# Bias rows made on all 128 partitions, and the first norm applied to token rows by a matmul with a scaled identity

## What was changed

The four bias rows are made on all 128 partitions: VectorE repeats the bias table 128 times along the columns, four matmuls (one per head, after dq) give each row on every partition, ScalarE copies them out, and the write to scratch takes 6.4 KB from each partition. The input norm of layer 0 takes the sum of squares on token rows (ScalarE, with an accumulator), scales an identity by the inverse root of each token, and multiplies the token rows with it, which transposes and norms in one; ScalarE and VectorE take the high and low parts straight from PSUM. The plain transposes that make `hT` move behind the dv projection. The weight loads no longer wait for x, the identity and the small vectors.

```diff
@@ def general_tasks():
-    order = [("vec",), ("rel",)] + [("xT", c) for c in range(DC)]
+    order = [("vec",)] + [("u0", c) for c in range(DC)]
     for l in (0, 1):
-        order.append(("ssq", 2 * l))
-        order += [("proj", l, s, j) for s in ORDER1 for j in range(JC)]
+        if l == 1:
+            order.append(("ssq", 2))
+        for s in ORDER1:
+            order += [("proj", l, s, j) for j in range(JC)]
+            if l == 0 and s == "dq":
+                order += [("rel", h) for h in range(HEADS)]
+            if l == 0 and s == "dv":
+                order += [("xT", c) for c in range(DC)]
...
-        scratch = nc.dram_tensor("bias_rows", [HEADS, P, RELW], F32, kind="Internal")
+        scratch = nc.dram_tensor("bias_rows", [P, HEADS * RELW], F32, kind="Internal")
...
-        RELROW = tile(7)[0:HEADS, 0:RELW]
+        RELB = tile(7)[0:33, 0:HEADS * P].rearrange("p (h m) -> p h m", h=HEADS)
+        RELROW = small[:, 0:HEADS * RELW].rearrange("p (h j) -> p h j", h=HEADS)
+        DIAG = tile(0)[:, 0:3 * P].rearrange("p (t m) -> p t m", t=3)
+        SQJ = tile(1)[:, 0:D]
...
@@ sync
-            sp.dma_start(XTOK, A["x"][0].rearrange("(t p) d -> p t d", p=P)).then_inc(x_in, 16)
-            sp.dma_start(MTOK, A["meta"]).then_inc(x_in, 16)
-
-            sp.wait_ge(x_in, 32)
-            sp.wait_ge(ident_in, 16)
-            sp.wait_ge(vec_in, 16 * 7)
+            for t in (0, 1):
+                sp.dma_start(XTOK[:, t, :], A["x"][0][t * P:(t + 1) * P, :]).then_inc(x_in[t], 16)
+            sp.dma_start(MTOK, A["meta"]).then_inc(x_in[2], 16)
...
@@ tensor
-            pe.wait_ge(init_done, 1)
-            fin(pe.matmul(gbank(("rel",))[0:HEADS, 0:RELW], REL, ONEHOT, start=True, stop=True), ("rel",))
-            pe.wait_ge(x_in, 32)
+
+            def turn_input(name, c, unit):
+                task = (name, c)
+                bank_free(task)
+                pe.matmul(gbank(task)[:, 0:META], MTOK[:, c * P:(c + 1) * P], unit(2), start=True, stop=True,
+                          is_transpose=name == "xT")
+                for t in (0, 1):
+                    i = pe.matmul(gbank(task)[:, META + t * P:META + (t + 1) * P], XTOK[:, t, c * P:(c + 1) * P],
+                                  unit(t), start=True, stop=True, is_transpose=name == "xT")
+                fin(i, task)
+
+            for i in range(3):
+                pe.wait_ge(x_in[i], 16)
+            pe.wait_ge(diag_ready, 1)
             for c in range(DC):
-                task = ("xT", c)
-                bank_free(task)
-                pe.transpose(gbank(task)[:, 0:META], MTOK[:, c * P:(c + 1) * P], ident[0:META, 0:META])
-                for t in (0, 1):
-                    i = pe.transpose(gbank(task)[:, META + t * P:META + (t + 1) * P],
-                                     XTOK[:, t, c * P:(c + 1) * P], ident[:, :])
-                fin(i, task)
+                turn_input("u0", c, lambda t: DIAG[:, t, :] if t < 2 else DIAG[0:META, 2, 0:META])
...
-                sum_squares(2 * l)
+                if l == 1:
+                    sum_squares(2)
                 for s in ORDER1:
                     for j in range(JC):
                         project(l, s, j)
+                    if l == 0 and s == "dq":
+                        pe.wait_ge(rel_rep, 1)
+                        for h in range(HEADS):
+                            task = ("rel", h)
+                            bank_free(task)
+                            fin(pe.matmul(gbank(task)[:, 0:RELW], RELB[:, h, :], ONEHOT, start=True, stop=True), task)
+                if l == 0:
+                    for c in range(DC):
+                        turn_input("xT", c, lambda t: ident[:, :] if t < 2 else ident[0:META, 0:META])
...
@@ scalar
-            full(act, ("rel",))
-            drain(act.copy(RELROW, gbank(("rel",))[0:HEADS, 0:RELW]), ("rel",))
...
+            def input_norm():
+                act.wait_ge(init_done, 1)
+                for i, x in ((2, MTOK), (0, XTOK[:, 0, :]), (1, XTOK[:, 1, :])):
+                    act.wait_ge(x_in[i], 16)
+                    n = META if i == 2 else P
+                    act.activation(SQJ[0:n, :], x, ACT.Square, accum_out=stat[0:n, i:i + 1]).then_inc(tok_ss, 1)
+                    act.wait_ge(tok_ss, (i + 1) % 3 + 1)
+                link(act.activation(stat[:, 0:3], stat[:, 0:3], ACT.Ln, scale=1.0 / D, bias=eps_t[:, 0:1]))
+                act.activation(stat[:, 0:3], stat[:, 0:3], ACT.Exp, scale=-0.5).then_inc(tok_inv, 1)
+                split_hi(act, 0)
+                drained(act, ("vec",))
+                for c in range(DC):
+                    if c in (3, 6):
+                        split_hi(act, c // 3)
+                    full(act, ("u0", c))
+                    act.activation(XH[:, c, :], gbank(("u0", c))[:, 0:T], ACT.Identity,
+                                   scale=vecT[:, c:c + 1]).then_inc(xh_ready, 1)
...
                 copy_proj(l, "dq", DQ)
+                if l == 0:
+                    for h in range(HEADS):
+                        full(act, ("rel", h))
+                        drain(act.copy(RELROW[:, h, :], gbank(("rel", h))[:, 0:RELW]), ("rel", h))
...
@@ vector
                 if l == 0:
-                    for n in range(AHEAD - 1):
-                        split_lo(dve, n)
+                    dve.wait_ge(tok_inv, 1)
+                    dve.wait_ge(ident_in, 16)
+                    for t in range(3):
+                        n = META if t == 2 else P
+                        ins = dve.tensor_scalar(DIAG[0:n, t, 0:n], ident[0:n, 0:n], stat[0:n, t:t + 1], None, ALU.mult)
+                    ins.then_inc(diag_ready, 1)
+                    split_lo(dve, 0)
+                    for c in range(DC):
+                        if c in (3, 6):
+                            split_lo(dve, c // 3)
+                        dve.wait_ge(xh_ready, c + 1)
+                        drain(dve.scalar_tensor_tensor(XL[:, c, :], gbank(("u0", c))[:, 0:T], vecT[:, c:c + 1],
+                                                       XH[:, c, :].bitcast(F32), ALU.mult, ALU.subtract),
+                              ("u0", c))
+                    dve.wait_ge(vec_in, 16 * 7)
+                    dve.tensor_copy(RELB, REL.unsqueeze(2).to_broadcast([33, HEADS, P])).then_inc(rel_rep, 1)
...
                         split_lo(dve, UNIT_OF[("proj", l, s, j)] + AHEAD)
+                if l == 0:
+                    for c in range(DC):
+                        task = ("xT", c)
+                        full(dve, task)
+                        drain(dve.tensor_copy(hT[:, c, :], gbank(task)[:, 0:T]), task)
...
@@ gpsimd
-            drained(pool, ("rel",))
-            pool.dma_start(scratch.ap(), RELROW.unsqueeze(1).to_broadcast([HEADS, P, RELW])).then_inc(rows_out, 16)
+            for h in range(HEADS):
+                drained(pool, ("rel", h))
+            pool.dma_start(scratch.ap(), small[:, 0:HEADS * RELW]).then_inc(rows_out, 16)
             pool.wait_ge(rows_out, 16)
-            shifted = scratch.ap().rearrange("h p j -> (h p j)")
-            pool.dma_start(bias[:, :, :], bass.AP(shifted.tensor, P - 1, [[RELW - 1, P], [P * RELW, HEADS], [1, T]])
+            shifted = scratch.ap().rearrange("p j -> (p j)")
+            pool.dma_start(bias[:, :, :], bass.AP(shifted.tensor, P - 1, [[HEADS * RELW - 1, P], [RELW, HEADS], [1, T]])
```

More of the change, by code:

```diff
@@ L294, in build @@
         XTOK = tile(10, 2)[:, 0:2 * D].rearrange("p (t d) -> p t d", t=2)
-        MTOK = tile(2)[0:META, 0:D]
+        MTOK = tile(12)[0:META, 0:D]
         MASKF = tile(3)[:, 0:len(LEVELS) * P].rearrange("p (v t) -> p v t", t=P)
@@ L441, in build @@
         vec_in = sem("vec_in")
-        x_in = sem("x_in")
+        x_in = [sem(f"x_in{i}") for i in range(3)]
+        tok_ss = sem("input_sum_squares_ready")
+        tok_inv = sem("input_rstd_ready")
+        diag_ready = sem("scaled_identity_ready")
+        rel_rep = sem("bias_table_repeated")
         rows_out = sem("bias_rows_written")
@@ L678, in sum_squares, with split_products @@
                 for c in range(DC):
-                    pe.wait_ge(sq_ready, DC * k + c + 1)
+                    pe.wait_ge(sq_ready, DC * (k - 1) + c + 1)
                     i = pe.matmul(gbank(task)[:, 0:T], ones[:, :], SQ[:, c, :], start=c == 0, stop=c == DC - 1)
                 fin(i, task)
-            def split_products(out, w_first, pairs, start, stop, ready=None, count=0):
+            def split_products(out, w_first, pairs, start, stop, ready=None):
                 for k, (wh, wl, xh, xl) in enumerate(pairs):
                     if ready is not None:
-                        pe.wait_ge(ready, count + k + 1)
+                        ready(k)
                     for p, (w, x) in enumerate(((wh, xh), (wh, xl), (wl, xh))):
@@ L693, in split_products, with product @@
                 return i
-            def product(task, order=range(DC), ready=None, count=0):
+            def product(task, order=range(DC), ready=None):
```

(35 more changed lines are left out.)

## What the kernel has to compute

```python
def rmsnorm(x, w):
    y = xf * lax.rsqrt(jnp.mean(xf * xf, axis=-1, keepdims=True) + EPS)
    return (y * w.astype(jnp.float32)).astype(x.dtype)

for l in range(DEPTH):
    u = rmsnorm(h, norm_mix[l])
    proj = u @ w_in[l]
    hq, hf, hv, hg, dq, dk, dv = (proj[..., c[j]:c[j + 1]] for j in range(7))
    o_hg = hgrn2_mixer(hq, hf, hv, hg, lb_all[l], hg_norm_w[l], valid)
    o_da = diff_attention(dq, dk, dv, lam, lam_init, da_subln_w[l], block_biases)
    h = h + jnp.concatenate([o_hg, o_da], axis=-1) @ w_out[l]
    ...

# attention_block_biases: one bias per head and distance
bias = jnp.transpose(tab[t5_causal_bucket(qp[:, None] - kp[None, :])], (2, 0, 1))
# diff_attention
p = jax.nn.softmax(s + bias[None, :, None], axis=-1)
```

## Where the time went without the edit

| | before |
|---|---|
| time, median of 3 runs | 1650.89 us |
| span of the profiled execution | 1649.7 us |
| TensorE busy | 1566.5 us (95%) |
| VectorE busy | 1273.2 us (77%) |
| ScalarE busy | 1083.7 us (66%) |
| share of TensorE in the chain that ended last | 88% |
| share of DMA in that chain | 3% |
| DMA rate, 20 to 30 us | 255 GB/s |
| DMA rate, 30 to 40 us | 35 GB/s |
| DMA rate, 40 to 50 us | 49 GB/s |
| TensorE busy, 40 to 50 us | 0.00 us |
| granted clock, 50 to 60 us | 0.55 |

### Profiler output for the unedited kernel

One profiled execution on the slowest core, in us unless ns is written; L12 is line 12 of the kernel. 1 busy time (PEld: TensorE's weight loads), 2 busy tenths in 40 slices (PEclk: granted clock), 3 DMA queues, 4 the chain that ended last, 5 costly groups with the idle time before them and its releaser, 6 DMA issues.

```text
span 1649.7 us, 24731 instructions
## 1 busy us (share of the span) xinstructions
PE 1566.5 (95%) x8697; PEld 1351.9 (82%) x8697; DVE 1273.2 (77%) x1531; ACT 1083.7 (66%) x1394; POOL 71.6 (4%) x51
## 2 busy tenths in 40 slices
PE   6699899999999888999999999999999999999995
PEld 5688789999888877888888888888888888888884
DVE  4379655554457747998998998998998998998995
ACT  3356544443447546887787787887887887787884
POOL 0004200000002500000000000000000000000000
PEclk9799999999999988999999999999999999999998
DMA  6522134455342178998998998998998998998960
GB/s 198 191 103 103 52 134 173 133 199 171 136 154 103 52 262 304 377 366 318 373 369 313 364 382 313 365 380 313 370 370 317 362 390 306 369 376 312 376 229 29
DMA packets 189228, 433.43 MB, mean 263 GB/s; under 512 B 6827, under 2 KB 9080, under 8 KB 189156
## 3 DMA queue, kind: packets, MB, share of 16 engines
q1 hardware_dynamic: 187456, 429.48, 71.6%
q0 software_dynamic: 1232, 2.60, 0.8%
q10 hardware_dynamic: 468, 0.40, 0.1%
HBM read 430.58 MB, written 1.87 MB: 262 GB/s over the span
## 4 chain that ended last, share of the span: by engine, by line
PE 88%; DVE 4%; DMA 3%; ACT 2%; issue 1%; DVEq 0%; ACTq 0%; POOL 0%; SPq 0%
PE bank L691 79%; DMA ring<-in_w_in_dram 3%; PE bank L964 2%; PE bank L995 1%; PE bank L1045 1%; PE bank L802 1%; PE bank L774 1%; DVE w_lo L436 1%; PE bank L680 0%; DVE tiles L1540 0%; PE bank L940 0%; PE bank L749 0%; PE bank L866 0%; ACT tiles L1187 0%; PE bank L761 0%
## 5 line engine op out<-in xcount | busy, mean ns | idle before, releaser
L1700 DVE TENSOR_TENSOR w_lo<-ring,w_hi 128x1024 fp32r<-128x1024 f32 x675 | 810.3, 1222 | 86.9 <-ACT w_hi L1339 58.8
L1339 ACT CAST w_hi<-ring 128x1024 fp32r<-128x1024 f32 x675 | 709.0, 1055 | 172.6 <-PE bank L691 171.9
L691 PE MATMUL bank<-w_hi,xg_hi 128*128 128x512 f32 x896 | 357.1, 399 | 1.6 <-DVE xg_lo L1733 1.6
L691 PE MATMUL bank<-w_lo,xg_hi 128*128 128x512 f32 x896 | 349.6, 390 | 0.0
L691 PE MATMUL bank<-w_hi,xg_lo 128*128 128x512 f32 x896 | 348.7, 389 | 0.0
L436 DVE TENSOR_TENSOR w_lo<-ring,w_hi 128x1024 fp32r<-128x1024 f32 x138 | 175.4, 1272 | 154.9 <-ACT w_hi L429 154.8
L691 PE MATMUL bank<-x_hi,w_hi 128*128 128x272 f32 x864 | 258.9, 300 | 30.7 <-DVE w_lo L436 15.9
L691 PE MATMUL bank<-x_hi,w_lo 128*128 128x272 f32 x864 | 253.6, 294 | 0.0
L691 PE MATMUL bank<-x_lo,w_hi 128*128 128x272 f32 x864 | 253.2, 293 | 0.0
L691 PEld LDWEIGHTS bank<-w_hi,xg_hi 128*128 128x128 f32 x896 | 168.3, 188 | 36.2 <-issue 3.4
L691 PEld LDWEIGHTS bank<-w_lo,xg_hi 128*128 128x128 f32 x896 | 168.2, 188 | 35.9
(11 more groups left out here) (235 smaller groups left out, 1413.7 us busy)
## 6 DMA issues: line engine op xcount, KB each, us to landing
ring<-in_moe_w_dram SPq DMA_DIRECT2D x338, 1024.0 KB, 7.1
ring<-in_w_in_dram SPq DMA_DIRECT2D x14, 2048.0 KB, 8.0
ring<-in_dense_w_dram SPq DMA_DIRECT2D x14, 2048.0 KB, 7.8
ring<-in_w_out_dram SPq DMA_DIRECT2D x4, 2048.0 KB, 7.8
ring<-in_dense_w_dram SPq DMA_DIRECT2D x2, 1536.0 KB, 7.8
ring<-in_dense_w_dram SPq DMA_DIRECT2D x2, 1024.0 KB, 5.3
tiles<-in_x_dram SPq DMA_DIRECT2D x1, 1024.0 KB, 5.6
out_dram<-u_tok SPq DMA_DIRECT2D x2, 512.0 KB, 3.8
```

The source lines that it names most:

```text
L691: i = pe.matmul(out, *((w, x) if w_first else (x, w)), start=start and k == 0 and p == 0, stop=stop and k == len(pairs) - 1 and p == 2)
L1339: act.copy(WH[:, (len(UNITS) + m) % NW, :], src).then_inc(hi_ready, 1)
L1700: dve.tensor_tensor(WL[:, i, :], src, WH[:, i, :].bitcast(F32), ALU.subtract).then_inc(lo_ready, 1)
```

## On the chip

Change in run time: -0.58%.

The kernel takes 1640.98 us (median of four runs, 1638.48 to 1642.32) against 1650.24 us before (median of four as well); the ratio is 0.9942, with a 95% interval of 0.9929 to 0.9955. The profiled execution of after spans 1640.5 us.

What follows compares the result with a forecast made beforehand. TensorE was taken to bound nearly the whole span, but a transfer to stop it in the first 90 us. Terms -15.9 - 1 - 4 + 6 + 3 = -11.9 us, kept to the end, gave 1639 us, range 1633 to 1645.

Steps and rivals of the forecast that it cites:

- stall before dk goes: Before the dk products: TensorE's 15.9 us stand on the split after the second weight slot disappears, -15.9 us.
- front: Start of the kernel: first projection product near 20 us instead of 23.84, eight scaled-identity chunks taking 8 us; 4 us saved.
- bias products after dq: On TensorE after dq: four added products, at most 1.49 us each, about half on a warm engine; +3 us.
- dk and dv products, no slow start: The 192 dk and dv products, 26.58 us after the idle stretch, lose about 1 us of slow start.
- plain transposes behind dv: On TensorE after dv: eight added transposes, 0.69 us a pair and a little for meta, about +6 us.
- the write would be quick from 128 partitions, and bias in time: Bias write after dq: 6.4 KB from each partition lands well under 10 us; bias needed only some 40 us later.
- the write was slow because so few partitions feed it: Bias write in the first 90 us: its 38.0 us wait was put down to only four partitions sending it.
- The way to the other side: Write stays slow, holding up hf weights: 16 us return, 9 us moved work stays, 4 us saved; 1656 us; slower 0.03.

## Review

### Why the prediction was right within its range, and wrong in two of its terms

The main cause of the measured gain: before, the bias write read four neighbouring partitions, took 39 us, and held up the weight loads packet by packet on the four DMA engines it used (48 packets of each in 10 us, 0.78 us for one of the write and 0.08 us for one of the weights), so that TensorE stood 15.9 us before the dk projection. The change makes the write land in 4.2 us. The cause is shown by the kernel before with one thing changed, the four rows moved to partitions 0, 4, 8 and 12: the wait for the write fell from 38.0 to 16.6 us, the stall vanished and the kernel took 1633.79 us instead of 1649.31. With the bias rows alone made and written as in the change, and the old norm left in place, the kernel took 1634.69 us. The other half, the new norm with its plain transposes, gives 5 to 6 us of it back.

Forecast were 1639 us, within 1633 to 1645; measured were 1640.98. The terms, by the two traces:

| step | forecast | measured |
|---|---|---|
| stall before dk goes | -15.9 us | -15.9 us |
| front (measured at the end of dq) | -4 us | +1.0 us (38.35 to 39.36 us) |
| bias products after dq | +3 us | +2.9 us |
| dk and dv products, no slow start | -1 us | -0.7 us (26.58 to 25.92 us) |
| plain transposes behind dv | +6 us | +3.8 us |
| sum | -11.9 us | -8.9 us |

- That the write would be quick from 128 partitions, and bias in time: right. It landed in 4.2 us, the read back 8.1 us after its own issue at 47.94 us, so at 56 us. TensorE needs it before its first hf product, at 74.5 us, and the softmax reads it at 78.5 us; that is 31 to 35 us behind the write's issue and not some 40, without consequence.
- That the write was slow because so few partitions feed it: half right. It is the source, but not the number of its partitions: with four partitions spaced by four a packet of 4.8 KB took 0.19 us instead of 0.77, with still at most four in flight. Nor is it the moment: written behind dq from partitions 0 to 3, it still took 37 us.
- The step that failed is the front: the first projection product was expected near 20 us instead of 23.84, 4 us saved. It came at 25.25 us. Meta, the last of the token rows to arrive, landed at 7.0 us and is squared first; three squares, one behind the other, then the logarithm, the exponential and the scaling bring the first scaled-identity product to 12.07 us. From there eight chunks took 1.69 us each, 13.5 us in all, where 8 had been reckoned. The price was taken by columns from a product of 400 columns (1.49 us), and these small products did not scale so: the 16 columns of meta cost 0.54 us a chunk where that price gives 0.06, and the 256 columns of x cost 1.15 us where it gives 0.95. Each product here is two instructions with a weight load each, and the loads alone come near these times: two of 16x128 took 0.50 us, four of 128x128 took 0.93 us. The Trainium skill, TensorE: Matmul & The Clock Gate, section LDWEIGHTS (loading the stationary operand), says that the load's time goes by columns and not by rows; the trace agrees (0.25 and 0.23 us each). The clock does not explain the miss: the product of 400 columns was read in the slow front of before, and took 0.72 us behind dq.
- The eight plain transposes behind dv, forecast at 6 us: the mechanism was right, the size too large. They were priced at 0.69 us a pair from the front of before, where TensorE ran slow; behind dv, on an engine that had been busy since 12 us, a pair takes 0.37 us.
- That the dk products lose their slow start: the size was about right, the reason not. The slow start after the idle stretch went, and another came in its place, behind the bias products, for about 1.4 us (next section but one).
- The way to the other side was a write that stays slow from 128 partitions and holds up the hf weights, with 1656 us. It did not come about. The nearest kernel is the change with one bias product behind dq, written from partitions 0 to 3: the write took 37 us and the kernel 1655.17. That the times agree is luck: TensorE stood 15.2 us for the bias itself, and not for weights that were held up.

The two misses, +5 us in front and -2.2 us behind dv, partly cancel, and that is luck: the time was missed by 2 us and not by 5. The range, 6 us to either side, would have held the larger miss too.

### What to carry to other kernels

When a load that is small enough for the time it has lands late, look at what else is on its DMA engines: here a write that read four neighbouring partitions kept four engines for 0.78 us a packet, and the weight loads waited for them packet by packet. Before rebuilding the work, try to move the source: four rows on partitions 0, 4, 8, 12 instead of 0 to 3 gave 15.5 us for a few lines (one copy of the bias table, a product with 16 columns and the write's access pattern), where the change studied here gained 9.3. And measure the halves of a double change apart: here one half gained 14.6 us and the other gave over 5 of them back.

### What the runs showed of the hardware that was not expected

TensorE's clock fell while it was busy all the time. The stretches of after from 38.00 us (length, busy us of PE, PEld, DVE, ACT and POOL with instructions, granted clock, DMA share, GB/s):

```profile
38.00:42.40 4.40, 4.40 (x20) 2.78 (x20) 0.97 (x1) 1.98 (x5) 0.00 (x0) 1.00 0.28 102
42.40:46.30 3.90, 3.90 (x20) 3.90 (x20) 1.23 (x1) 1.32 (x2) 0.69 (x1) 0.56 0.44 169
46.30:54.00 7.70, 7.70 (x62) 7.70 (x62) 2.45 (x2) 3.60 (x6) 0.77 (x1) 1.00 1.00 362
```

Just behind the eight f32 instructions of the bias products (39.36 to 42.24 us) the granted clock is 0.56, mostly the lower level of 1.2 GHz, for nearly 4 us, with no idle time ahead of it. In the kernel before with its four rows on spaced partitions, and so no f32 products at that place, the same stretch had a clock of 1.00 and 34 products instead of 20. By their pace behind it (62 in 7.70 us) the 20 products would have taken 2.5 us: the fall cost about 1.4 us. The kernel with the bias part alone, which has the same four products at 37 us, falls too (0.61 from 39.9 to 43.8 us); the one with a single bias product behind dq does not (1.00 from 40.1 to 54 us). That goes with the f32 products as the cause, but what in them brings it about was not tested apart.

In the front of after the granted clock is given as 1.00 throughout, yet the projection products from 25.2 to 29.0 us take 0.43 us, as in before from 25.2 to 28.1 us at a granted clock of 0.50, and 0.29 us only after that. The durations decide: at the start of these traces a granted clock of 1.00 does not mean full speed.
